# The first five weight loads of a hybrid decoder layer, issued from ScalarE's queue beside SyncE's

## The chip, the cores and the metric

The kernel runs as one program on 8 cores of one Trainium2 chip. The metric is the device time of the slowest core, in microseconds (us), and a kernel's time is the median of its runs. The engines are called PE (TensorE), DVE (VectorE), ACT (ScalarE), POOL (GpSimd) and SP (SyncE). SP does nothing but issue DMAs here. A profile shows one execution of its own.

## The reference, cut to what matters

One residual layer: a pre-RMSNorm, one wide input projection whose columns feed two groups of heads, sparse attention with a top-k indexer in one and a gated linear recurrence in the other, an output projection, and a final norm.

```python
h = rms_norm(x, mix_norm)                      # 528 tokens (16 meta + 512) x 1024
proj = einsum('btd,de->bte', h, w_in)          # w_in: 1024 x 4680 columns, all float32
aq, ak, av, ag, iq, ik, iw, hq, hf, hi, hg = split_columns(proj)
o_attn = sparse_attention(...)                 # indexer scores, top 128 of 512 keys, softmax
o_hgrn = hgrn2(hq, hf, hi, lower_bound)        # chunkwise recurrence, values are hi
y = h + einsum('bte,ed->btd', mixed, w_out)
```

The change touches only how the inputs of the very first projection, `hi` (512 columns), reach the chip's memory.

## The kernel before

Each core holds all 528 tokens but finishes 64 of them. The projection is computed group by group, and a group is 512 columns of `w_in`. The products are kept near float32 exactness by splitting both factors: a block of tokens `xT[k]` (128 of the 1024 rows of the transposed tokens, 264 KB) becomes `hT_hi[k]` on ACT and `hT_lo[k]` on DVE, a chunk of weights `w_raw` becomes `w_hi` on ACT (the very first on DVE) and `w_lo` on DVE or POOL, and each product takes three matmuls, hi by hi (line 1190), hi by low weights (1193) and low tokens by hi weights (1196).

The order of everything is written out by hand, in one table for each engine. A queue or an engine goes through its table strictly in order.

- `PE_PLAN` begins with 12 warm-up matmuls on ones, and then has steps such as `hi 3 1`: token tile 3, block k = 1 of group `hi`. The prediction writes such a step as (3,1). The order is (3,0), (1,0), (3,1), (0,0), (0,1), (2,0), (1,1), (2,1), (0,2), and so on; (2,5) is the first step with block 5 and (0,6) the first with block 6. Each step is three matmuls of 512 columns.
- `ACT_PLAN` has `hT k` (line 696, waits for `xT[k]` and for the gains `mix_g`) and `high hi q` (line 706, waits for chunk q). Its order is hT 0, high hi 1, hT 1, hT 2, high hi 2, hT 3, high hi 3, hT 4, hT 5, high hi 4, hT 6.
- `DVE_PLAN` begins high hi 0, lo hi 0, hT 0, lo hi 1, hT 1.
- `SP_PLAN` lists the loads. Group `hi` comes in five chunks: 0 and 1 hold one block each (256 KB), 2, 3 and 4 hold two (512 KB). A load waits only if its slot in `w_raw` was used before; there are 12 slots, so the first twelve loads wait for nothing.

Besides SP's, ACT has a DMA queue. Before the change it carries `mix_g` (4 KB) at the start, and eight small copies later (line 830). ACT then waits for POOL's `s_p` and runs a small activation (line 677), ahead of which ACT's table is loaded.

Of the kernel before, what the change touches and what calls it, by code (L numbers as in the profile page):

```python
# [126 lines left out]
probT 3, pv 1, ag 1, pv 2, o1 0, pv 3, pv_own, ag 2-3, o1 1, asum, qT ag, o0 0, mixAT, o0 1-3, o1 2-3  # L127
"""
ACT_PLAN = """
hT 0, high hi 1, hT 1, hT 2, high hi 2, hT 3, high hi 3, hT 4, hT 5, high hi 4, hT 6, norm 4, hT 7, norm 3  # L130
high ikw 0, out hi 1, norm 0, norm 1, out hi 4, high hf 2, norm 2, high hf 0, out hi 2, out hi 3, out hi 0, R 0
R 1, high hf 1, out iq, ikT, high hf 3, qT iq, kiT, high ak 0, floor, high ak 1, index 0, index 1, spread 0
index 2, index 3, summed, spread 1, high ak 2, high ak 3, spread 2, out hq, spread 3, qT hq, logs, kdT 0, kdT 1
kdT 2, kdT 3, qexp, decays, high av 1, out ak 0 0, out ak 0 1, high av 0, out ak 1 0, S, out ak 1 1, kswap 0
out aq, out ak 2 0, out ak 2 1, hout, out ak 3 0, high av 2, ksplit 0, ksplit 1, high av 3, out ak 3 1, kswap 1
qT aq, biases, out av 0, ksplit 2, ksplit 3, out av 1, out hg, score 0, score 1, qT hg, score 2, score 3, out av 2
probT 0, probT_own, probT 1, probT 2, out av 4, out av 3, probT 3, attn, out ag, qT ag, low 0, final 0, low 1
final 1
"""
DVE_PLAN = """  # L140
high hi 0, lo hi 0, hT 0, lo hi 1, hT 1, hT 2, lo hi 2, hT 3, lo hi 3, hT 4, hT 5, lo hi 4, hT 6, hT 7, lo ikw 0
# [11 lines left out]
krope 1, hnorm, lo av 2, lo av 3, krope 2, krope 3, asum, final 0, final 1  # L153
"""
SP_PLAN = """
xT 0, w hi 0, w hi 1, xT 1, ident, xT 2, w hi 2, xT 3, w hi 3, xT 4, x 4, admit, xT 5, w hi 4, xT 6, xT 7, x 3
w iq 3, w ikw 0, w iq 0, x 0, w hf 2, x 1, w hf 0, w iq 1, x 2, w iq 2, tables, w hf 1, w hq 0, w hq 1, w hf 3
w hg 2, w hq 2, w ak 1, w hq 3, w aq 0, w ak 0, w hg 1, pad, w ak 3, rotations, w ak 2, w o0 3, w av 0, w aq 1
w av 1, w o0 1, w aq 2, w aq 3, w ag 3, w av 2, w av 3, w hg 0, w o1 3, w hg 3, w o0 2, w ag 0, w ag 1, residual
w o1 1, w o0 0, w o1 2, w o1 0, w ag 2  # L160
"""


# [16 lines left out]
ON_PE, ON_ACT, ON_DVE, ON_POOL, ON_SP = (steps_of(p) for p in (PE_PLAN, ACT_PLAN, DVE_PLAN, POOL_PLAN, SP_PLAN))  # L180


def of(steps, *kinds):
    return [s for s in steps if s[0] in kinds]

CHUNKS = [s[1:] for s in of(ON_SP, "w")]
PROJ = of(ON_PE, "proj")
FIRST_K = [s[1:4] for s in PROJ if s[4] == 0]  # L190
LAST_K = [s[1:4] for s in PROJ if s[4] == last_step(s[1])]
# [26 lines left out]
RAW_SLOT, RAW_TURN, RAW_FORMER = slots_of(LOADED, CHUNKS)  # L218
HIGH_SLOT, HIGH_TURN, HIGH_FORMER = slots_of(SPLIT, [c for c in CHUNKS if c[0] not in PLAIN])


FIRST = [c for c in CHUNKS if len(CHUNK_KS[c[0]][c[1]]) == 1]
WHOLE = [c for c in CHUNKS if c not in FIRST and c[0] != "ikw"]

# [44 lines left out]
def hymba_layer(nc, tokens, tokens_t, w_first, w_chunks, w_ik, mix_g, idx_g, idx_b, attn_g, lb_logits, hgrn_g, final_g,  # L269
                t_kcos, t_ksin, t_slot, t_own, t_admit, t_pad, t_kept, t_ident, t_fold, out):  # L270
    with ExitStack() as ctx:
# [9 lines left out]
        with ExitStack() as r:  # L281
            xT = sb("xT", [P, KC, NT], where=r)
# [10 lines left out]
        probT_own = sb("probT_own", [OWN, PAIRS, P])  # L293
# [25 lines left out]
        attn = sb("attn", [P, PAIRS, P])  # L319
# [28 lines left out]
        with ExitStack() as r:  # L348
            probT = sb("probT", [P, 2, 512], where=r)
# [10 lines left out]
        with ExitStack() as r:  # L360
            ikT = sb("ikT", [IKW, SEQ], where=r)
# [144 lines left out]
        def raw(c):  # L506
            return w_raw[:, RAW_SLOT[c], 0:width(c)]
# [33 lines left out]
        @block.sync  # L541
        def _(sp):
            def load(to, source, done):
                sp.dma_start(to, source).then_inc(done, 16)

            for step in ON_SP:
                kind = step[0]
                if kind == "x":
                    t = step[1]
                    c0, r = TILES[t]  # L550
                    n = norms.index(t)
                    if n >= XS:
                        sq.wait(sp, norms[n - XS])
                    load(x_t[0:r, n % XS, :], tokens[c0:c0 + r, :], s_x[t])
                    if t == OWNT:
                        load(x_t[OWN:P, n % XS, :], tokens[c0:c0 + r, :], s_x[t])
                elif kind == "xT":
                    load(xT[:, step[1], :], tokens_t[step[1]], s_xT[step[1]])
                elif kind == "w":
                    c = step[1:]  # L560
                    wait_used(sp, RAW_FORMER[c])
                    source = w_ik if c[0] == "ikw" else w_first[c[1]] if c in FIRST else w_chunks[WHOLE.index(c)]
                    load(raw(c), source, s_loaded[RAW_SLOT[c]])
                elif kind == "ident":
                    load(ident[:], t_ident, s_ident)
                elif kind == "tables":
                    load(logits, lb_logits, s_logits)
                    for e in range(2):
                        load(kept_f32[e * OWN:(e + 1) * OWN, :, :], t_kept, s_kept)
                    load(idx_gb[:, 0, :], idx_g.broadcast_to([P, 64]), s_ik)  # L570
                    load(idx_gb[:, 1, :], idx_b.broadcast_to([P, 64]), s_ik)
                    load(slot_rot[:], t_slot, s_ik)
                    load(own_rot[:], t_own, s_ownrot)
                    load(fold[:], t_fold, s_fold)
                elif kind == "pad":
                    load(pad[:], t_pad.broadcast_to([P, OWN0]), s_pad)
                elif kind == "admit":
                    load(admit[:], t_admit, s_admit)
                    load(gain_a, attn_g, s_gains)
                    load(gain_h, hgrn_g, s_gains)  # L580
                elif kind == "rotations":
                    load(kcos[:], t_kcos, s_krot)
                    load(ksin[:], t_ksin, s_krot)
                elif kind == "residual":

                    for j in range(4):
                        k_done.wait(sp, j)
# [78 lines left out]
        def _(act):  # L666
# [808 lines left out]
```

## Time and profile before

| | |
|---|---|
| time, median of 3 runs (lowest to highest) | 188.07 us (187.5 to 192.4) |
| profiled execution, its own time | 182.83 us |
| its span, first to last instruction, slowest core | 180.6 us (core 7) |
| spans of the 8 cores | 178.6 to 180.6 us |
| PE busy on core 7 | 168.3 us, 93% |
| ACT busy, DVE busy | 76.5 us (42%), 102.4 us (57%) |
| DMA moved, mean | 30.61 MB, 170 GB/s |

The profile's times count from the first instruction of a core. Its own time of 182.83 us is 2.2 us more than its span, and lies 5.2 us below the median of the runs. So single executions differ by more than a few microseconds, and a part of the kernel can be read only within one execution.

### The profile page before, as it was taken

The numbers are of one execution on the slowest core, as the hardware profiler recorded it, in microseconds if no ns is written. First come the engines' busy times: TensorE is split into PE (matmuls) and PEld (weight loads), VectorE is DVE, ScalarE is ACT, GpSimd is POOL, SyncE is SP. The second block draws the span as 40 slices with busy tenths as digits, with TensorE's granted clock in tenths as the row PEclk, the third lists the DMA queues.
The fourth block names the chain that finished last, engine by engine and source line by source line (L and its number), as shares of the span: only waits on it lengthen the run. The fifth ranks groups of instructions, "written<-read, shape, count | busy, mean of one in ns | idle before, by whom it ended". The sixth has DMA issues, their size and how long they took to land.

```text
span 180.6 us, 2899 instructions; the slowest of 8 cores (178.6 to 180.6 us)
## 1 busy us (share of the span) xinstructions
PE 168.3 (93%) x1082; PEld 128.0 (71%) x1082; DVE 102.4 (57%) x214; ACT 76.5 (42%) x131; POOL 36.8 (20%) x44
## 2 busy tenths in 40 slices
PE   6689999999999999999999999999899999999930
PEld 5357787654599699979889799798665688664400
DVE  1556153026567388999979975951998140012361
ACT  3363295268250763474793103182042433253051
POOL 0000009701030310440009101586500000001030
PEclk9978999999999999999999999999999999999997
DMA  4998999999999570098303251319100997430002
GB/s 130 209 314 223 307 357 328 347 259 381 318 338 198 172 200 4 0 325 256 120 0 120 64 169 32 118 19 320 41 0 12 318 220 269 127 109 0 0 0 58
DMA packets 10957, 30.61 MB, mean 170 GB/s; under 512 B 2224, under 2 KB 2864, under 8 KB 10944
## 3 DMA queue, kind: packets, MB, share of 16 engines
q1 hardware_dynamic: 10672, 30.17, 55.2%
q10 hardware_dynamic: 272, 0.27, 0.7%
q8 instruction: 8, 0.13, 0.3%
q14 instruction: 5, 0.04, 0.1%
HBM read 29.90 MB, written 0.26 MB: 167 GB/s over the span
## 4 chain that ended last, share of the span: by engine, by line
PE 82%; DVE 5%; DMA 4%; issue 2%; ACT 2%; ACTq 1%; POOL 1%; SPq 1%; POOLq 0%
PE psum L1190 18%; PE psum L1196 17%; PE psum L1193 17%; PE psum L1212 14%; DMA xT<-tokens_t 4%; PE psum L1186 3%; PE psum L1309 2%; PE psum L1256 2%; PE psum L1342 2%; PE psum L1258 2%; ACTq L830 1%; PE psum L1358 1%; DVE work L1051 1%; DVE top L1048 1%; PE psum L1408 1%
## 5 line engine op out<-in xcount | busy, mean ns | idle before, releaser
L1190 PE MATMUL psum<-hT_hi,w_hi 128*128 128x264 f32 (+1 forms) x136 | 40.8, 300 | 0.0
L1196 PE MATMUL psum<-hT_hi,w_lo 128*128 128x264 f32 (+1 forms) x136 | 39.6, 291 | 0.0
L1193 PE MATMUL psum<-hT_lo,w_hi 128*128 128x264 f32 (+1 forms) x136 | 39.5, 290 | 0.0
L1190 PE MATMUL psum<-w_hi,hT_hi 128*128 128x512 f32 (+1 forms) x64 | 26.0, 407 | 2.2 <-ACT hT_hi L696 1.9
L1190 PEld LDWEIGHTS psum<-hT_hi,w_hi 128*128 128x128 f32 (+1 forms) x136 | 25.2, 185 | 3.9 <-issue 1.8
L1196 PE MATMUL psum<-w_hi,hT_lo 128*128 128x512 f32 (+1 forms) x64 | 26.0, 407 | 0.3 <-DVE hT_lo L911 0.2
L1193 PEld LDWEIGHTS psum<-hT_lo,w_hi 128*128 128x128 f32 (+1 forms) x136 | 25.3, 186 | 0.9
L1193 PE MATMUL psum<-w_lo,hT_hi 128*128 128x512 f32 (+1 forms) x64 | 25.8, 404 | 0.0
L1196 PEld LDWEIGHTS psum<-hT_hi,w_lo 128*128 128x128 f32 (+1 forms) x136 | 25.2, 185 | 0.7
L517 DVE TENSOR_TENSOR w_lo<-w_raw,w_hi 128x1024 fp32r<-128x1024 f32 (+2 forms) x13 | 15.4, 1181 | 9.6 <-ACT w_hi L706 9.6
L706 ACT ACTIVATE w_hi<-w_raw 128x1024 fp32r<-128x1024 f32 (+2 forms) x17 | 17.0, 1006 | 8.5 <-DMA w_raw<-w_chunks 3.5
L1212 PE MATMUL psum<-w_raw,hT_plain 128*64 128x512 f32 x80 | 20.2, 608 | 0.0
L517 POOL TENSOR_TENSOR w_lo<-w_raw,w_hi 128x1024 fp32r<-128x1024 f32 x5 | 11.9, 2395 | 24.0 <-ACT w_hi L706 24.0
L1190 PEld LDWEIGHTS psum<-w_hi,hT_hi 128*128 128x128 f32 (+1 forms) x64 | 11.8, 185 | 5.7 <-ACT hT_hi L696 2.3
L1196 PEld LDWEIGHTS psum<-w_hi,hT_lo 128*128 128x128 f32 (+1 forms) x64 | 11.7, 183 | 4.5 <-DVE hT_lo L911 1.1
L1193 PEld LDWEIGHTS psum<-w_lo,hT_hi 128*128 128x128 f32 (+1 forms) x64 | 11.8, 184 | 3.4 <-DVE w_lo L517 0.5
L1048 DVE MAX8 top<-work 64x8 f32<-64x512 f32 x16 | 10.9, 682 | 0.3
L1051 DVE MATCH_REPLACE8 work<-top,work 64x512 f32<-64x512 f32 x16 | 10.7, 668 | 0.0
L911 DVE SCALAR_TENSOR_TENSOR hT_lo<-xT,small,hT_hi 128x528 fp32r<-128x528 f32 x8 | 6.1, 767 | 5.3 <-ACT hT_hi L696 5.3
L650 POOL TENSOR_TENSOR k_swap<-k_swap,ksin 128x528 f32<-128x528 f32 x4 | 5.7, 1443 | 16.2 <-DMA k_swap<-k_raw 16.2
L696 ACT ACTIVATE hT_hi<-xT,small 128x528 fp32r<-128x528 f32 x8 | 5.9, 735 | 7.1 <-DMA xT<-tokens_t 5.2
L1212 PEld LDWEIGHTS psum<-w_raw,hT_plain 128*64 128x64 f32 x80 | 4.5, 136 | 5.3 <-issue 3.8
(193 smaller groups left out, 248.4 us busy)
## 6 DMA issues: line engine op xcount, KB each, us to landing
w_raw<-w_chunks SPq DMA_DIRECT2D x43, 512.0 KB, 8.0
xT<-tokens_t SPq DMA_DIRECT2D x8, 264.0 KB, 9.3
x_t<-tokens SPq DMA_DIRECT2D x3, 512.0 KB, 13.6
w_raw<-w_first SPq DMA_DIRECT2D x2, 256.0 KB, 4.6
x_t<-tokens SPq DMA_DIRECT2D x2, 256.0 KB, 9.6
x_t<-tokens SPq DMA_DIRECT2D x1, 320.0 KB, 12.8
w_raw<-w_ik SPq DMA_DIRECT2D x1, 288.0 KB, 10.5
kcos<-t_kcos SPq DMA_DIRECT2D x1, 264.0 KB, 4.1
```

Of the source, the lines that this page charges most:

```text
L517: return eng.tensor_tensor(low_part(c), raw(c), high_part(c).bitcast(F32), ALU.subtract)
L650: pool.tensor_tensor(k_swap[:, j, :], k_swap[:, j, :], ksin[:], ALU.mult).then_inc(k_sin.sem, 1)
L696: act.activation(hT_hi[:, k, :], xT[:, k, :], ACT.Copy, scale=gain_x[:, k:k + 1]).then_inc(hhi.sem, 1)
L706: act.activation(high_part(c), raw(c), ACT.Copy).then_inc(whi.sem, 1)
L911: dve.scalar_tensor_tensor(out=hT_lo[:, k, :], in0=xT[:, k, :], scalar=gain_x[:, k:k + 1], in1=hT_hi[:, k, :].bitcast(F32), op0=ALU.mult, ...
L1048: last_round = mark(dve.max(top8[:], work[:]))
L1051: last_round = mark(dve.match_replace(work[:], top8[:], work[:], TAKEN))
L1186: ins = pe.transpose(b[0:c, w * i:w * i + r], src, ident[0:r, 0:r])
L1190: pe.matmul(dst, a_hi, m_hi, start=first, stop=False)
L1193: pe.matmul(dst, a_hi, m_lo, start=False, stop=False)
L1196: return pe.matmul(dst, a_lo, m_hi, start=False, stop=last)
L1212: ins = pe.matmul(bank(banks(u), u)[lanes, :], a, raw(c)[:, e * 512:(e + 1) * 512], start=first, stop=last)
```

## The change

The five loads `w hi 0` to `w hi 4` leave SP's table and head ACT's. ACT issues them right behind `mix_g`, ahead of its table load and of everything else. The order of the other loads on SP stays. Slots, semaphores and the plans of PE, DVE and POOL stay as they were.

```diff
 ACT_PLAN = """
-hT 0, high hi 1, hT 1, hT 2, high hi 2, hT 3, high hi 3, hT 4, hT 5, high hi 4, hT 6, norm 4, hT 7, norm 3
+w hi 0, w hi 1, w hi 2, w hi 3, w hi 4, hT 0, high hi 1, hT 1, hT 2, high hi 2, hT 3, high hi 3, hT 4, hT 5
...
 SP_PLAN = """
-xT 0, w hi 0, w hi 1, xT 1, ident, xT 2, w hi 2, xT 3, w hi 3, xT 4, x 4, admit, xT 5, w hi 4, xT 6, xT 7, x 3
+xT 0, xT 1, ident, xT 2, xT 3, xT 4, x 4, admit, xT 5, xT 6, xT 7, x 3, w iq 3, w ikw 0, w iq 0, x 0, w hf 2, x 1
...
-CHUNKS = [s[1:] for s in of(ON_SP, "w")]
+CHUNKS = [s[1:] for s in of(ON_ACT, "w") + of(ON_SP, "w")]
...
+        def load_weights(eng, c):
+            wait_used(eng, RAW_FORMER[c])
+            source = w_ik if c[0] == "ikw" else w_first[c[1]] if c in FIRST else w_chunks[WHOLE.index(c)]
+            eng.dma_start(raw(c), source).then_inc(s_loaded[RAW_SLOT[c]], 16)
...
             act.dma_start(gain_x, mix_g).then_inc(s_gain, 16)
+            for step in of(ON_ACT, "w"):
+                load_weights(act, step[1:])
             act.wait_ge(s_p, 1)
             act.activation(spare, mhalf[:, 0:1], ACT.Copy)
```

What stands on SP's queue at the start of the program, before the change (`w_first` are chunks 0 and 1 of `hi`, `w_chunks` the later ones, `x_t` the untransposed tokens that the norms need):

```order
L544 DMA xT<-tokens_t 128x528
L544 DMA w_raw<-w_first 128x512 x2
L544 DMA xT<-tokens_t 128x528
L544 DMA ident<-t_ident 128x128
L544 DMA xT<-tokens_t 128x528
L544 DMA w_raw<-w_chunks 128x1024
L544 DMA xT<-tokens_t 128x528
L544 DMA w_raw<-w_chunks 128x1024
L544 DMA xT<-tokens_t 128x528
L544 DMA x_t<-tokens 64x1024 x2
```

The same place after it:

```order
L548 DMA xT<-tokens_t 128x528 x2
L548 DMA ident<-t_ident 128x128
L548 DMA xT<-tokens_t 128x528 x3
L548 DMA x_t<-tokens 64x1024 x2
L548 DMA admit<-t_admit 64x512
```

The second block of tokens is now SP's second load instead of its fourth, and nothing stands between the blocks but `ident` and, ahead of block 5, `x_t` and `admit` with two small ones.

ACT's own stream at the start of the program, before:

```order
L675 DMA small<-mix_g 128x8
L677 ACT_TABLE_LOAD
L677 ACTIVATE small<-small 128x1
L696 ACTIVATE hT_hi<-xT,small 128x528
L706 ACTIVATE w_hi<-w_raw 128x512
L696 ACTIVATE hT_hi<-xT,small 128x528 x2
```

And after:

```order
L676 DMA small<-mix_g 128x8
L517 DMA w_raw<-w_first 128x512 x2
L517 DMA w_raw<-w_chunks 128x1024 x3
L680 ACT_TABLE_LOAD
L680 ACTIVATE small<-small 128x1
L699 ACTIVATE hT_hi<-xT,small 128x528
L709 ACTIVATE w_hi<-w_raw 128x512
L699 ACTIVATE hT_hi<-xT,small 128x528 x2
```

Five issues now stand ahead of ACT's table load and of its first conversion.

## Rows read from the trace of the kernel before

**Rows 1.** Spans and mean granted TensorE clock of three of the eight cores.

```profile
core 0: 179.8 us, clock 0.992
...
core 4: 178.8 us, clock 0.988
...
core 7: 180.6 us, clock 0.984
```

**Rows 2.** The page, busy time of each engine, share of the span.

```profile
PE 168.3 (93%) x1082; PEld 128.0 (71%) x1082; DVE 102.4 (57%) x214; ACT 76.5 (42%) x131; POOL 36.8 (20%) x44
```

**Rows 3.** Core 7 by stages: busy us per engine, then PEclk, DMA share, GB/s.

```profile
0.00:4.50 4.50, 3.06 (x8) 2.45 (x9) 0.48 (x1) 1.51 (x3) 0.29 (x5) 1.00 0.46 131
4.50:9.00 4.50, 3.13 (x12) 1.65 (x10) 2.49 (x4) 1.43 (x3) 0.00 (x0) 1.00 0.92 208
9.00:13.50 4.50, 3.69 (x11) 2.57 (x12) 2.39 (x3) 3.17 (x4) 0.00 (x0) 0.74 0.97 313
```

**Rows 4.** Core 7, timeline of ACT: start us, us, instruction, idle before it and releaser.

```profile
1.16 1.28 ACT L677 ACT_TABLE_LOAD   x1 [1.16 <-PEq L1471]
2.46 0.20 ACT L677 ACTIVATE small<-small 128x1 f32<-128x1 f32 x1
4.48 0.74 ACT L696 ACTIVATE hT_hi<-xT,small 128x528 fp32r<-128x528 f32 x1 [1.81 <-DMA small<-mix_g]
7.21 0.63 ACT L706 ACTIVATE w_hi<-w_raw 128x512 fp32r<-128x512 f32 x1 [2.00 <-DMA w_raw<-w_first]
8.91 0.73 ACT L696 ACTIVATE hT_hi<-xT,small 128x528 fp32r<-128x528 f32 x1 [1.07 <-DMA xT<-tokens_t]
...
20.32 0.74 ACT L696 ACTIVATE hT_hi<-xT,small 128x528 fp32r<-128x528 f32 x1 [3.15 <-DMA xT<-tokens_t]
22.32 1.06 ACT L706 ACTIVATE w_hi<-w_raw 128x1024 fp32r<-128x1024 f32 x1 [1.26 <-DMA w_raw<-w_chunks]
```

**Rows 5.** Core 7, issues on the two DMA queues in the first 7 us.

```profile
0.72 0.41 ACTq L675 DMA_DIRECT2D small<-mix_g  x1
0.73 0.39 SPq L544 DMA_DIRECT2D xT<-tokens_t  x1
...
1.18 0.89 SPq L544 DMA_DIRECT2D w_raw<-w_first  x2
...
2.10 0.43 SPq L544 DMA_DIRECT2D xT<-tokens_t  x1
...
4.47 0.78 SPq L544 DMA_DIRECT2D w_raw<-w_chunks  x1
...
5.30 1.72 SPq L544 DMA_DIRECT2D xT<-tokens_t  x1
```

**Rows 6.** Core 7, timeline of DVE: the first conversion of weights and its low part.

```profile
4.80 0.43 DVE L932 CAST w_hi<-w_raw 128x512 fp32r<-128x512 f32 x1 [3.41 <-DMA w_raw<-w_first]
5.26 0.69 DVE L517 TENSOR_TENSOR w_lo<-w_raw,w_hi 128x512 fp32r<-128x512 f32 x1
```

**Rows 7.** Core 7, timeline of PE: first matmuls of steps (3,1) and (2,5).

```profile
9.70 0.46 PE L1190 MATMUL psum<-w_hi,hT_hi 128*80 128x512 f32 x1 [1.86 <-ACT hT_hi L696]
...
22.78 0.39 PE L1190 MATMUL psum<-w_hi,hT_hi 128*128 128x512 f32 x1
```

**Rows 8.** Core 0, timeline of PE: step (3,1), step (2,5), and the step behind it.

```profile
9.53 0.46 PE L1190 MATMUL psum<-w_hi,hT_hi 128*80 128x512 f32 x1 [1.54 <-ACT hT_hi L696]
...
21.12 0.50 PE L1190 MATMUL psum<-w_hi,hT_hi 128*128 128x512 f32 x1
...
22.26 0.40 PE L1190 MATMUL psum<-w_hi,hT_hi 128*128 128x512 f32 x1
```

**Rows 9.** Core 0, timeline of ACT: hT 5, and the conversion of chunk 4.

```profile
20.33 0.74 ACT L696 ACTIVATE hT_hi<-xT,small 128x528 fp32r<-128x528 f32 x1 [2.77 <-DMA xT<-tokens_t]
22.11 1.06 ACT L706 ACTIVATE w_hi<-w_raw 128x1024 fp32r<-128x1024 f32 x1 [1.04 <-DMA w_raw<-w_chunks]
```

**Rows 10.** Core 4, timeline of PE: first matmul of step (2,5).

```profile
20.87 0.39 PE L1190 MATMUL psum<-w_hi,hT_hi 128*128 128x512 f32 x1
```

More of the change, by code:

```diff
@@ L129 @@
 ACT_PLAN = """
-hT 0, high hi 1, hT 1, hT 2, high hi 2, hT 3, high hi 3, hT 4, hT 5, high hi 4, hT 6, norm 4, hT 7, norm 3
[L131 to L138, printed above, removed]
+w hi 0, w hi 1, w hi 2, w hi 3, w hi 4, hT 0, high hi 1, hT 1, hT 2, high hi 2, hT 3, high hi 3, hT 4, hT 5
+high hi 4, hT 6, norm 4, hT 7, norm 3, high ikw 0, out hi 1, norm 0, norm 1, out hi 4, high hf 2, norm 2, high hf 0
+out hi 2, out hi 3, out hi 0, R 0, R 1, high hf 1, out iq, ikT, high hf 3, qT iq, kiT, high ak 0, floor, high ak 1
+index 0, index 1, spread 0, index 2, index 3, summed, spread 1, high ak 2, high ak 3, spread 2, out hq, spread 3
+qT hq, logs, kdT 0, kdT 1, kdT 2, kdT 3, qexp, decays, high av 1, out ak 0 0, out ak 0 1, high av 0, out ak 1 0, S
+out ak 1 1, kswap 0, out aq, out ak 2 0, out ak 2 1, hout, out ak 3 0, high av 2, ksplit 0, ksplit 1, high av 3
+out ak 3 1, kswap 1, qT aq, biases, out av 0, ksplit 2, ksplit 3, out av 1, out hg, score 0, score 1, qT hg
+score 2, score 3, out av 2, probT 0, probT_own, probT 1, probT 2, out av 4, out av 3, probT 3, attn, out ag, qT ag
+low 0, final 0, low 1, final 1
 """
@@ L155 @@
 SP_PLAN = """
-xT 0, w hi 0, w hi 1, xT 1, ident, xT 2, w hi 2, xT 3, w hi 3, xT 4, x 4, admit, xT 5, w hi 4, xT 6, xT 7, x 3
[L157 to L160, printed above, removed]
+xT 0, xT 1, ident, xT 2, xT 3, xT 4, x 4, admit, xT 5, xT 6, xT 7, x 3, w iq 3, w ikw 0, w iq 0, x 0, w hf 2, x 1
+w hf 0, w iq 1, x 2, w iq 2, tables, w hf 1, w hq 0, w hq 1, w hf 3, w hg 2, w hq 2, w ak 1, w hq 3, w aq 0, w ak 0
+w hg 1, pad, w ak 3, rotations, w ak 2, w o0 3, w av 0, w aq 1, w av 1, w o0 1, w aq 2, w aq 3, w ag 3, w av 2
+w av 3, w hg 0, w o1 3, w hg 3, w o0 2, w ag 0, w ag 1, residual, w o1 1, w o0 0, w o1 2, w o1 0, w ag 2
 """
@@ L559, in _ @@
                 elif kind == "w":
[L560 to L563, printed above, removed]
+                    load_weights(sp, step[1:])
                 elif kind == "ident":
```

## The prediction, made before the changed kernel ran

> **What bounds the kernel now.** First the spans of the cores, then the busy shares, then the start of the program by stages, then the start row by row. The slowest core is busy on PE for 168.3 us of 180.6, 93% [rows 2], so PE in the order of its table is the bound, and the time falls only where PE stands still or runs at its lower clock. The stages show where that is: PE is busy for 3.06, 3.13 and 3.69 us of the first three stretches of 4.5 us, and in the third the mean granted clock is 0.74 [rows 3]. The gap is at step (3,1). It starts at 9.70 us after 1.86 us of idle time, released by ACT's hT_hi [rows 7]. That is hT 1, which runs from 8.91 for 0.73 us, and itself waited for the block xT 1 [rows 4]. This block was the fourth load on SP's queue, issued at 2.10 us [rows 5], and so took 6.8 us to arrive.
>
> The issue is not what makes it late. One takes 0.39 to 0.45 us, the two of `w_first` together 0.89 [rows 5], while the transfers keep the 16 DMA engines busy for 0.92 and then 0.97 of the time in the second and third stretch, though with 208 GB/s in one and 313 in the other [rows 3]. The queue is ahead of the data.
>
> How far does a shift at the start reach? Step (2,5) starts at 22.78 us on core 7 and at 20.87 on core 4 [rows 7, 10], 1.91 us apart, and their spans differ by 1.8 us [rows 1]. I take the shift at (2,5) as reaching the end in full.
>
> **The issues, part by part.** Five issues leave SP. SP fills its queue faster than it empties, so nothing behind them comes sooner by that. On ACT they stand ahead of the table load. At 0.45 us each, with the short gaps between them 0.47, the six issues (with the gains) end near 0.72 + 6 x 0.47 = 3.5 us. The table load of 1.28 us and the small activation of 0.20 follow [rows 4], so hT 0 can start near 5.1 us, where it started at 4.48. That is 0.6 us later, and behind it on ACT stand high hi 1 and hT 1. The cover is the data itself: high hi 1 waits for chunk 1 until 7.21 us [rows 4], and PE's warm-up with its first two steps ends before the next data is there in any case. I price the five issues at 0, and at up to 0.6 us if the data came at once.
>
> **The order of arrival.** Two queues now feed the same 16 engines, which were the limit with one. No row shows two loaded queues side by side, so I bound the sharing. Taken row for row (each load is 128 rows, and ACT's chunks of 512 KB have rows twice as long), the pairs are xT 1 with chunk 0, ident with chunk 1, xT 2 with chunk 2, xT 3 with chunk 3, xT 4 with chunk 4. Taken byte for byte, the first pairs stay nearly the same and chunks 2 to 4 come somewhat later. What each load has in front of it, itself included, in KB by the sizes of the loads:
> - chunk 0: 520 before, 784 after;
> - xT 1: 1040 before, 784 after;
> - chunk 1: 776 before, 1104 after (1040 by bytes);
> - chunk 2 and chunk 3: 1880 and 2656, before and after;
> - xT 5: 3826 before, 4338 after, since chunk 4 (512 KB) now arrives ahead of it;
> - chunk 4: 4338 before, 3432 after; xT 6 and xT 7: 4602 and 4866, unchanged.
>
> To turn KB into time I read the arrivals of before on core 7: 776 KB at about 7.2 us, 1040 at 8.9 and 4338 at 22.3 [rows 4], 520 at 4.8 [rows 6].
>
> The Trainium skill, page "DMA: Bandwidth & Descriptors", section "Queues, rings and completion order", says that each DMA engine takes turns between its queues, a packet at a time; no run here shows it yet. By it the sharing would be close to my row-for-row one, and the sum would not change.
>
> **Step (3,1).** xT 1 gets ahead of chunk 1, but ACT's order is high hi 1, then hT 1, and chunk 1 now shares with xT 1 and arrives with 1104 KB, near 9.0 us. So high hi 1 runs from 9.0 to 9.7 (0.63 us), hT 1 to 10.45 (0.73), and (3,1) starts near 10.5, where it started at 9.70: **0.8 us later**. The conversion of chunk 1, which used to lie in the wait for xT 1, now stands behind the last arrival. At the very start chunk 0 comes near 7.2 instead of 4.8 us; with 0.43 us of cast and 0.69 of the low part [rows 6] the first two steps run from about 7.7 to 10, so they just fit in front. On core 0 it is the same: (3,1) moves from 9.53 [rows 8] to about 10.3.
>
> **Step (2,5).** On core 0 this step already meets its data: it takes 1.14 us, from 21.12 to 22.26 [rows 8], where three matmuls take 0.70, since hT 5 starts at 20.33 as xT 5 lands [rows 9]. After the change xT 5 has 4338 KB in front of it, what chunk 4 had, which landed at 22.11 on core 0 [rows 9]. So hT 5 ends near 22.9, the low part on DVE near 23.7, and the next step starts near 24.0 instead of 22.26: 1.7 us later. The 0.8 us from (3,1) are inside this, since PE would arrive at 21.9 and wait. Core 0's span of 179.8 becomes 181.5. On core 7 PE is already late at this step (22.78, through its stretch at the lower clock). xT 5 would land at 22.3 there [rows 4], hT 5 would end at 23.1, and PE arrives at 23.6 with the low clock or 22.1 without it, so core 7 gets 0.7 to 0.8 us later, 181.4. Core 4 would be near 179.6. The later blocks have what they had in front, and PE reaches them later, so they add nothing.
>
> **Sum.** The slowest core goes from 180.6 to 181.5 us, +0.9. With a little for a second core that falls to the lower clock, as PE now stands still for longer on all of them before (3,1), I take **+1.0 us**. On the profiled execution's own 182.83 us that is 183.8, and on the median of 188.07 it is **189.1 us**, 0.5% slower. The mean granted clock of 0.74 in one stretch of 4.5 us [rows 3] is worth about half of the part at the lower clock, some 1.2 to 1.7 us; where PE waits at (2,5) anyway, a part of it is absorbed.
>
> **Rival 1, the early rate rises: faster.** The second stretch moves only 208 GB/s while the engines are busy for 0.92 of it, the third 313 [rows 3]. If that low rate comes from one queue's handling of one load after another, a second queue overlaps it. 1104 KB would arrive near 7 instead of 9 us, (3,1) would start at 8.5, and core 7 would gain up to 1.7 us at (2,5), where xT 5 comes 2 us sooner than I have it. Core 0 gains only 0.3, since it meets xT 5 there in any case, and it becomes the slowest: 179.5, that is -1.1, or 187.0 us. If the stretch at the lower clock also goes everywhere, other cores gain more but core 0 decides. Against it: a busy share of 0.92 says that the engines had work throughout. The Trainium skill, same page, section "Issuing engines are not separate DMA queues", says that issuing from several engines saves only the time to issue. By that rule alone nothing of this gain would come.
>
> **Rival 2, nothing moves.** If loads on the two queues finish so that chunk 1 and xT 5 land when they did, because the slowest of the 16 engines decides and not the order, the time stays at 188.1 us within 0.4.
>
> **Rival 3, ACT is held in its issues: slower by much.** SP's ninth issue takes 0.78 and its tenth 1.72 us [rows 5], when eight or nine loads are in flight. So there is a limit, and nothing shows whether each queue has its own. If it is common, both queues reach it near 2.6 us, and ACT's fourth and fifth load wait for landings, with the table load and hT 0 behind them. With the last issue ending near 7.6, hT 0 starts at 9.1, high hi 1 and hT 1 follow, and (3,1) comes at 11.4, +1.7; PE stands still from the end of the warm-up to 9.9 and likely falls to the lower clock on all cores, +1.5. Core 0 would end at 183.0, +2.4 on the slowest, 190.5 us. If ACT has to wait for two landings more, until 9.3, it is +4.1, 192.2. From a last issue at about 9 us on the kernel is slower by more than 2%.
>
> **How the numbers follow.** The forecast of 189.1 gets 0.50 (its own range 188.3 to 190.6), rival 1 0.22, rival 2 0.10, rival 3 0.18, of which about half beyond 2%. A difference of 2%, 3.8 us, is about what a measurement of this kernel can tell from none, as its runs lie between 187.5 and 192.4. Rival 1's bound is 3 us (PE's whole 1.86 us and most of the lower clock), so more than 2% faster needs noise besides. Hence 0.05 faster, 0.84 the same, 0.11 slower. The range of 8 in 10 reaches from rival 1 with its gain somewhat larger to rival 3 up to near its end: 185.8 to 192.0.
>
> **What the changed profile would show.** Right: ACT's six issues take about 0.45 us each, hT 0 starts near 5.1, high hi 1 is released by chunk 1 near 9 us and hT 1 starts right behind it without idle time, (3,1) starts near 10.5, and on core 0 step (2,5) waits for hT 5. Wrong: hT 1 still ends an idle time released by xT 1; chunk 1 lands before 8 us (rival 1); an issue of ACT's over 1 us (rival 3). The number is wrong if the first 9 us move clearly more than 1.5 MB, or if a shift at (2,5) is taken up further on.

## The result, and the profile after

| | before | after |
|---|---|---|
| first comparison, median (lowest to highest) | 187.78 us (183.27 to 192.4), 4 runs | 189.66 us (187.94 to 190.81), 4 runs |
| ratio of the times, 95% interval | | 1.0295 [1.0233, 1.0357] |
| second comparison, another chip | 184.44 us, 23 runs | 185.09 us, 12 runs; 1.0056 [1.0011, 1.0101] |
| third comparison, another chip | 186.37 us, 11 runs | 184.74 us, 6 runs; 1.0073 [0.9999, 1.0147] |
| profiled execution, own time / slowest span | 182.83 / 180.6 us | 189.06 / 185.2 us |

The first comparison says 3% slower, where 0.5% was forecast. The two later ones, with more runs, say 0.6 and 0.7%. The ratios compare fast runs alone, without those in which a die ran longer at a lower clock or which were over 1.5% above the fastest, so they can differ from the quotient of the medians, and the core medians below leave out cores with a mean clock under 0.95. The time is the slowest of eight cores, so one late core in eight makes it jump. The runs also list the span of every core, and the **median of all core spans of all runs** is far steadier. It is 179.3 us for the kernel before on the second and the third chip, and 181.5, 181.1 and 180.8 us for the changed kernel on the three chips. So the change costs a typical core 1.5 to 1.8 us, 0.8 to 1.0%, on the two chips that ran many of both.

Spans and mean granted TensorE clock of the changed kernel's cores, where [rows 1] had 178.8 to 180.6 us with clocks of 0.984 and above:

```profile
core 0: 181.8 us, clock 0.978
...
core 4: 181.3 us, clock 0.977
core 5: 185.2 us, clock 0.975
...
core 7: 180.5 us, clock 0.977
```

The page, which is of core 5, the slowest, has the busy times, and the clock and the transfers in 40 slices of 4.6 us:

```profile
PE 170.4 (92%) x1082; PEld 129.4 (70%) x1082; DVE 103.6 (56%) x214; ACT 75.9 (41%) x131; POOL 37.5 (20%) x44
...
PEclk9969999999999999999999999999799999999997
DMA  6799999989997370095303241346000699430002
GB/s 122 219 303 255 247 328 326 340 220 316 334 319 285 76 288 4 8 334 225 117 0 113 73 158 29 117 138 231 0 0 5 202 262 311 134 116 0 0 0 57
```

PE did the same matmuls in 170.4 us instead of 168.3 [rows 2]. The line of the clock shows two stretches at the lower clock, a 6 in the third slice and a 7 at 130 us. The first two slices move 122 and 219 GB/s, where the same slices of the kernel before moved 130 and 209 on core 7, so the early rate has not risen.

Core 0's ACT at the start (start us, us, instruction, idle before it and its releaser), against [rows 4] and [rows 5]:

```profile
0.72 0.41 ACTq L676 DMA_DIRECT2D small<-mix_g  x1
1.17 0.94 ACTq L517 DMA_DIRECT2D w_raw<-w_first  x2
2.13 1.59 ACTq L517 DMA_DIRECT2D w_raw<-w_chunks  x3
3.75 1.28 ACT L680 ACT_TABLE_LOAD   x1 [3.75 <-issue]
...
5.16 0.72 ACT L699 ACTIVATE hT_hi<-xT,small 128x528 fp32r<-128x528 f32 x1
8.98 0.63 ACT L709 ACTIVATE w_hi<-w_raw 128x512 fp32r<-128x512 f32 x1 [3.11 <-DMA w_raw<-w_first]
9.52 0.72 ACT L699 ACTIVATE hT_hi<-xT,small 128x528 fp32r<-128x528 f32 x1
```

The six issues take 0.41 to 0.62 us each (1.59 for the three of 512 KB), hT 0 starts at 5.16, high hi 1 is released by chunk 1 at 8.98, and hT 1 follows without idle time. That much is as forecast. Core 0's DVE, against [rows 6]:

```profile
8.24 0.43 DVE L935 CAST w_hi<-w_raw 128x512 fp32r<-128x512 f32 x1 [6.86 <-DMA w_raw<-w_first]
8.71 0.69 DVE L521 TENSOR_TENSOR w_lo<-w_raw,w_hi 128x512 fp32r<-128x512 f32 x1
```

And core 0's PE, from the warm-up through (3,0), (1,0) and (3,1) to the return of the clock, against [rows 8]:

```profile
2.46 4.42 PE L1281 MATMUL psum<-hT_own 128*128 128x512 f32 x10
8.82 0.44 PE L1193 MATMUL psum<-w_hi,hT_hi 128*80 128x512 f32 x1 [1.94 <-DVE w_hi L935]
...
10.65 0.63 PE L1193 MATMUL psum<-w_hi,hT_hi 128*128 128x512 f32 x1
...
11.93 0.63 PE L1193 MATMUL psum<-w_hi,hT_hi 128*80 128x512 f32 x1
...
13.21 0.55 PE L1193 MATMUL psum<-w_hi,hT_hi 128*128 128x512 f32 x1
13.59 0.39 PE L1196 MATMUL psum<-w_lo,hT_hi 128*128 128x512 f32 x1
```

The idle time has moved from in front of (3,1) to in front of the very first product, where PE stands 1.94 us until DVE's cast of chunk 0. From 10.1 us on, a matmul of 512 columns takes 0.63 us instead of 0.39 for about 3.4 us: the granted clock is at the lower of its two levels, 1.2 instead of 2.4 GHz. The same stages as [rows 3], on core 0 after:

```profile
0.00:4.50 4.50, 3.06 (x7) 2.49 (x8) 0.48 (x1) 0.74 (x1) 0.29 (x5) 1.00 0.53 103
4.50:9.00 4.50, 2.56 (x7) 1.47 (x5) 0.72 (x2) 1.38 (x4) 0.00 (x0) 1.00 0.88 245
9.00:13.50 4.50, 4.08 (x10) 2.60 (x10) 2.81 (x5) 2.46 (x4) 0.00 (x0) 0.62 0.97 293
```

Before, one core of the eight had such a stretch in its first 16 us (core 7, [rows 3]). Now five have (0, 1, 3, 5 and 7). In the table below, this count stands for each kernel's profiled execution, beside the mean start of four steps over the eight cores, read from PE's timelines. The last column is to be compared within a chip. The second chip ran the kernel before, the changed kernel again, the arrival order on one queue, chunk 0 on SP and the changed kernel with 18 warm-ups. The third ran the changed kernel for the third time, the issues behind the table load, and the last two rows. Chunk 0 late and chunk 4 early ran on a fourth chip, where the kernel before had 179.4 [179.2, 180.1].

| kernel | (3,0) | (3,1) | (2,5) | (0,6) | cores with an early low stretch | median core span of all runs [95%] |
|---|---|---|---|---|---|---|
| before | 6.23 | 9.35 | 21.14 | 24.72 | 1 | 179.3 [179.2, 179.5] |
| changed kernel, first | 7.83 | 10.63 | 22.49 | 26.16 | 5 | 181.5 [181.4, 181.8] |
| again | 7.66 | 10.33 | 22.26 | 25.89 | 4 | 181.1 [180.8, 181.3] |
| third | 7.62 | 10.38 | 22.52 | 26.18 | 4 | 180.8 [180.5, 181.0] |
| arrival order on one queue | 7.64 | 10.30 | 22.41 | 26.09 | 5 | 180.6 [180.5, 180.8] |
| before, chunk 0 late | 7.49 | 10.27 | 22.00 | 25.46 | 4 | 179.9 [179.6, 180.3] |
| before, chunk 4 early | 6.51 | 9.05 | 21.94 | 26.25 | 0 | 180.4 [180.0, 180.8] |
| changed, chunk 0 on SP | 7.17 | 10.31 | 24.54 | 28.00 | 2 | 182.1 [182.0, 182.8] |
| changed, 18 warm-ups | 7.95 | 10.18 | 21.67 | 25.27 | 0 | 180.4 [180.1, 180.8] |
| changed, issues behind the table load | 7.88 | 10.71 | 22.65 | 26.23 | 4 | 181.2 [180.6, 181.4] |
| before, 18 warm-ups | 7.70 | 9.24 | 20.82 | 24.38 | 0 | 179.4 [179.2, 179.8] |
| before, tokens first | 6.29 | 9.12 | 20.80 | 24.26 | 0 | 179.4 [179.2, 180.1] |

What is late at (0,6) stays late to the end. From the start of that step to the end of the span it is 154.3 to 154.7 us on five of the eight cores of the kernel before and on 14 of the 24 in the changed kernel's three profiles; the others take 154.8 to 160.7 us. The section on k_lo tells what holds some of them up.

The table also lets the loss at (0,6) be split. In the first profile of the changed kernel the five cores with the low stretch start (0,6) at 26.74 us on the mean, the three without it at 25.18, and the seven without it in the kernel before at 24.50. So the later arrivals alone cost 0.7 us, and a core with the low stretch loses up to 1.6 us more. Up to, since chunk 0 also landed later on those five (7.0 to 8.2 us) than on the other three (6.3 to 6.7).

### The profile page after: what moved, and what is told of

Its sections match the earlier page's. It is cut to its first block, busy times and chain, and to the rows that moved or that the text cites. A ratio compares the mean times of both kernels' runs of the same rounds, so it can differ in the third digit from the quotient of the medians.

```text
span 185.2 us, 2899 instructions; the slowest of 8 cores (180.0 to 185.2 us)
## 1 busy us (share of the span) xinstructions
PE 170.4 (92%) x1082; PEld 129.4 (70%) x1082; DVE 103.6 (56%) x214; ACT 75.9 (41%) x131; POOL 37.5 (20%) x44
## 4 chain that ended last, share of the span: by engine, by line
PE 70%; DMA 14%; SPq 4%; DVE 3%; issue 2%; ACT 2%; ACTq 1%; POOL 1%; POOLq 0%; DVEq 0%
PE psum L1193 15%; PE psum L1199 14%; PE psum L1196 14%; PE psum L1215 11%; DMA xT<-tokens_t 8%; DMA w_raw<-w_chunks 6%; SPq L548 4%; PE psum L1189 3%; PE psum L1312 2%; PE psum L1345 2%; PE psum L1259 2%; PE psum L1261 2%; ACTq L833 1%; PE psum L1361 1%; PE psum L1411 1%
## 5 line engine op out<-in xcount | busy, mean ns | idle before, releaser
L1196 PE MATMUL psum<-w_lo,hT_hi 128*128 128x512 f32 (+1 forms) x64 | 26.4, 412 | 0.2 <-DVE w_lo L521 0.2
L521 POOL TENSOR_TENSOR w_lo<-w_raw,w_hi 128x1024 fp32r<-128x1024 f32 x5 | 12.0, 2401 | 24.3 <-ACT w_hi L709 24.3
L651 POOL TENSOR_TENSOR k_swap<-k_swap,ksin 128x528 f32<-128x528 f32 x4 | 6.4, 1613 | 14.5 <-DMA k_swap<-k_raw 14.5
## 6 DMA issues: line engine op xcount, KB each, us to landing
x_t<-tokens SPq DMA_DIRECT2D x2, 256.0 KB, 15.3
```

Source lines behind the costliest of these rows:

```text
L651: pool.tensor_tensor(k_swap[:, j, :], k_swap[:, j, :], ksin[:], ALU.mult).then_inc(k_sin.sem, 1)
L1196: pe.matmul(dst, a_hi, m_lo, start=False, stop=False)
```

## The experiments

### The same kernel again, twice

No edit. The question is how much of the 3% is the kernel's.

> The changed kernel once more, as the yardstick of this set. Theory A (the loss is a later start of group hi on every core, plus TensorE's clock falling between 8 and 14 us on most cores, plus a late wait near 128 us on some cores that comes and goes): ratio to before 1.01 to 1.03, in the profile at least four cores with a stretch at the lower clock before 15 us, step (0,6) on average 1.0 to 2.0 us later than before, and the late long wait for k_lo on 0 to 4 cores. Rival (the late wait is part of the change): the late wait again on three cores or more and never in the kernel before.

> The changed kernel a third time. The first comparison (four runs) gave a ratio of 1.0295, the second (twelve) 1.0056. Theory A: the cores' median span is 181.1 us within 0.4 again, 1.8 us over the kernel before, and the ratio of times lies near 1.01, since a few late cores set the time of both kernels. Rival (the first comparison was the true one): median span over 182.5 us, ratio over 1.02.

Measured: 1.0056 [1.0011, 1.0101] and 1.0073 [0.9999, 1.0147], with core medians 1.8 and 1.5 us above before's. The first comparison had four runs on each side, and each of the changed kernel's four had a slowest core of 185.2 to 188.3 us beside a core median of 181.5. The part that comes again is 0.6 to 0.7% of the time, less than the 1 to 3% that was expected of the first repeat. The core medians explain about 1.2 of the 3%. In the one run of the four that was profiled, the rest is a late core (core 5, 185.2 us) and 1.6 us more outside the spans than in the profile before; what made the slowest cores of the other three runs late is not known.

### Is it the queue, or the order in which the loads arrive?

All loads stay on SP's queue, in the order in which they land in the changed kernel:

```diff
-xT 0, w hi 0, w hi 1, xT 1, ident, xT 2, w hi 2, xT 3, w hi 3, xT 4, x 4, admit, xT 5, w hi 4, xT 6, xT 7, x 3
+xT 0, xT 1, w hi 0, ident, w hi 1, xT 2, w hi 2, xT 3, w hi 3, xT 4, w hi 4, x 4, admit, xT 5, xT 6, xT 7, x 3
```

> The kernel before with all loads on SP, but in the order in which they arrive in the changed kernel: xT 0, xT 1, hi 0, ident, hi 1, xT 2, hi 2, xT 3, hi 3, xT 4, hi 4, then x 4, admit, xT 5. Nothing is issued by ACT. Theory A (the order of arrival does it): within 1% of the changed kernel, w_hi 0 not before 7 us, the lower clock before 15 us on at least four cores. Rival (the second queue or ACT's issues do it): within 0.5% of the kernel before, no early stretch at the lower clock on most cores.

Measured: 1.0075 [1.0032, 1.0119], 184.76 us, median core span 180.6, 1.3 us above before. All four step times are within 0.2 us of those of the changed kernel's repeat on the same chip, and five cores have the early low stretch. So the order of arrival brings most of the loss without a second queue and without an issue on ACT. The changed kernel stood at 181.1 on this chip; the 0.5 us between them is hardly clear of the intervals, the ratios (1.0056 and 1.0075) don't show it, and its cause, if it has one, stays open.

Then the two halves of that order alone, both on SP. Chunk 0 late:

```diff
-xT 0, w hi 0, w hi 1, xT 1, ident, xT 2,
+xT 0, xT 1, w hi 0, ident, w hi 1, xT 2,
```

> The kernel before, with xT 1 ahead of chunk 0 of hi and ident ahead of chunk 1 on SP; w hi 4 stays behind xT 5. It is the other half of the order. Theory A: the first step starts at 7 to 8 us, (3,1) at 9.8 to 11, about half of the cores show a stretch at the lower clock before 15 us, median span +0.8 to +1.5 us. Rival (the clock does not follow from the late start): median span no more than +0.5 us and a share of cores below 0.983 as in the kernel before (7%).

And chunk 4 ahead of xT 5:

```diff
-xT 4, x 4, admit, xT 5, w hi 4, xT 6,
+xT 4, w hi 4, x 4, admit, xT 5, xT 6,
```

> The kernel before, with w hi 4 moved up on SP to stand behind xT 4, ahead of x 4, admit and xT 5; nothing else moves and ACT issues nothing. It is the half of the order that delays xT 5. Theory A (start and xT 5 both cost, the start most): (3,1) as before, xT 5 lands about 1.5 us later, step (2,5) waits on most cores, (0,6) 0.3 to 1.7 us later, median span of all cores +0.4 to +1.0 us, few cores (under 15%) with a clock mean below 0.983. Rival (the start alone costs): median span within 0.2 us of the kernel before.

Measured: 185.42 us and median core span 179.9 (+0.5) for chunk 0; 193.59 us and 180.4 (+1.0) for chunk 4. The times of the kernel before reach from 183.2 to 200.2 us on this chip, so only the core spans say something. Core 4 of the first, PE:

```profile
2.46 3.60 PE L1278 MATMUL psum<-hT_own 128*128 128x512 f32 x10
7.63 0.43 PE L1190 MATMUL psum<-w_hi,hT_hi 128*80 128x512 f32 x1 [1.58 <-DVE w_hi L932]
...
9.46 0.63 PE L1190 MATMUL psum<-w_hi,hT_hi 128*128 128x512 f32 x1
```

Core 5 of the second, PE at step (2,5), and ACT's hT 5 in the next fence:

```profile
20.88 0.39 PE L1196 MATMUL psum<-w_hi,hT_lo 128*128 128x512 f32 x1
23.22 0.50 PE L1190 MATMUL psum<-w_hi,hT_hi 128*128 128x512 f32 x1 [1.95 <-ACT hT_hi L696]
...
24.83 0.63 PE L1193 MATMUL psum<-w_lo,hT_hi 128*128 128x512 f32 x1
```

```profile
22.43 0.74 ACT L696 ACTIVATE hT_hi<-xT,small 128x528 fp32r<-128x528 f32 x1 [6.23 <-DMA xT<-tokens_t]
```

Each half makes its own wait, and each wait can bring the lower clock behind it: at 8.3 us on this core of the first, at 25.1 and 24.3 us on cores 1 and 5 of the second, which end at 183.6 and 183.0 us. In the second, step (2,5) takes 1.14 us or more on all eight cores, and PE waits more than 0.2 us in front of it on seven.

The costs, +0.5 and +1.0, add up to roughly the +1.3 of both together, but the +0.5 is not clear of noise, as its interval overlaps that of the kernel before. It is also under the +0.8 to +1.5 that was expected: the median core sees little of a low stretch that only half of the cores have. In its profile the four cores with the stretch start (0,6) at 26.2 us, the four without it at 24.8. The expectation that the start would cost the most was wrong; the later xT 5 cost at least as much.

### ACT's issues

The loads are issued behind ACT's table load and its small activation instead of ahead of them:

```diff
             act.dma_start(gain_x, mix_g).then_inc(s_gain, 16)
-            for step in of(ON_ACT, "w"):
-                load_weights(act, step[1:])
             act.wait_ge(s_p, 1)
             act.activation(spare, mhalf[:, 0:1], ACT.Copy)
+            for step in of(ON_ACT, "w"):
+                load_weights(act, step[1:])
```

> The changed kernel with ACT's five issues moved behind its table load and its small activation, so that the table is there at 2.7 us and chunk 0 is issued at 2.7 instead of 1.2 us. It asks for the 0.5 us by which the changed kernel's median span lies over the one-queue kernel of the same order (181.1 against 180.6). Theory A (the data decides, not ACT's time at the start): chunk 0 lands later by up to 1 us, the first step starts later, median span 181.1 or up to 1 us more. Rival (the issues ahead of the table cost the 0.5 us): median span 180.6 or less.

Measured: 1.012 [1.0006, 1.0234], 187.16 us, median core span 181.2 beside 180.8 of the changed kernel on the same chip. Core 1, ACT:

```profile
1.17 1.28 ACT L678 ACT_TABLE_LOAD   x1 [1.17 <-PEq L1474]
1.23 0.87 ACTq L517 DMA_DIRECT2D w_raw<-w_first  x2
...
3.85 0.73 ACT L699 ACTIVATE hT_hi<-xT,small 128x528 fp32r<-128x528 f32 x1 [1.19 <-DMA small<-mix_g]
8.16 0.63 ACT L709 ACTIVATE w_hi<-w_raw 128x512 fp32r<-128x512 f32 x1 [3.57 <-DMA w_raw<-w_first]
```

The queue issues while the table load runs, so chunk 0 is issued at 1.23 us and not at 2.7, as was expected. hT 0 starts 1.3 us sooner, and nothing comes of it, since the next conversion waits 3.57 us for chunk 1. That agrees with a price of 0 for the five issues.

### Chunk 0 back on SP

```diff
-w hi 0, w hi 1, w hi 2, w hi 3, w hi 4, hT 0, high hi 1, hT 1,
+w hi 1, w hi 2, w hi 3, w hi 4, hT 0, high hi 1, hT 1,
...
-xT 0, xT 1, ident, xT 2,
+xT 0, w hi 0, xT 1, ident, xT 2,
```

> The changed kernel with chunk 0 of hi back on SP, behind xT 0; ACT issues chunks 1 to 4. Theory A (chunk 0 arriving at 6.3 to 8.2 us instead of 4.2 to 5.5 leaves PE idle behind the warm-up, and the clock falls): the first step starts near 6.5 us as before, the early stretch at the lower clock is gone from most cores, and about 1.5 us of the loss comes back, ratio 1.000 to 1.010. Rival (ACT's issues, or the later xT 5): no more than 0.3 us comes back.

Measured: 1.0182 [1.0122, 1.0242], 186.99 us, median core span 182.1: 1.0 us worse than the changed kernel on the same chip, where 1.5 us were expected to come back. Core 0, ACT:

```profile
14.77 0.73 ACT L699 ACTIVATE hT_hi<-xT,small 128x528 fp32r<-128x528 f32 x1 [5.01 <-DMA xT<-tokens_t]
15.41 1.04 ACT L709 ACTIVATE w_hi<-w_raw 128x1024 fp32r<-128x1024 f32 x1
```

And its PE:

```profile
16.60 0.47 PE L1193 MATMUL psum<-w_hi,hT_hi 128*128 128x512 f32 x1 [2.04 <-ACT w_hi L709]
17.76 0.50 PE L1196 MATMUL psum<-w_lo,hT_hi 128*128 128x512 f32 x1 [0.70 <-DVE w_lo L521]
...
19.38 0.63 PE L1193 MATMUL psum<-w_hi,hT_hi 128*128 128x512 f32 x1
```

The first step does come sooner (7.17 us on the mean, where 6.5 was expected), and the early low stretch is left on two cores. But every load on SP is now one load further back, and ACT's chunks are one further ahead: xT 2 has 2904 KB landed in front of it, itself included, where it had 1880. Step (0,2), which needs it, starts at 15.75 to 16.94 us, where it stood at 14.1 to 16.8 in the changed kernel, and two cores fall to the lower clock behind that wait, at 17.7 and 18.6 us. The sharing rule of the prediction would have told this, had it been applied to this experiment too.

### The clock behind the warm-up

Eighteen warm-up matmuls instead of twelve, in the changed kernel and then in the kernel before:

```diff
-warm 12,
+warm 18,
```

> The changed kernel with 18 warm-up matmuls in place of 12. Six more at 0.23 to 0.43 us reach to 7.9 or 9 us, where the first step starts at 6.9 to 8.8 now. Theory A (the idle time behind the warm-up brings the lower clock): fewer cores with an early stretch at it, step (0,6) 0.5 to 1.5 us sooner on those, ratio 0.5 to 1% lower than the changed kernel's. Rival (the data alone sets it): same time as the changed kernel or slower by what the warm-up overruns.

> The kernel before with 18 warm-up matmuls instead of 12. It asks if the longer warm-up, which took 0.7 us off the changed kernel's median span, helps here too. Theory A: here the first step starts at 5.6 to 6.7 us and PE waits 0.6 to 1.9 us ahead of (3,1), so the warm-up mostly fills idle time, the few early stretches at the lower clock go, and the median span stays within 0.3 us of 179.3. Rival (the longer warm-up pushes the first steps past the arrival of xT 1): median span +0.5 us or more. Its profile also shows how often the long k_lo comes with the order of before: theory 0 or 1 core of 8.

Core 0 of the changed kernel with 18, PE:

```profile
2.46 5.20 PE L1281 MATMUL psum<-hT_own 128*128 128x512 f32 x16
8.45 0.43 PE L1193 MATMUL psum<-w_hi,hT_hi 128*80 128x512 f32 x1 [0.79 <-DVE w_hi L935]
...
10.76 0.39 PE L1193 MATMUL psum<-w_hi,hT_hi 128*80 128x512 f32 x1
```

Chunk 0 comes just as late, but PE stands still for 0.79 us in front of it instead of 1.94, and no core falls to the lower clock near there. Step (2,5) starts 0.6 to 0.9 us sooner than in the changed kernel's profiles, and the median core span is 180.4, which is 0.7 us less than the changed kernel's on the same chip. The 1.1 us that still lie between it and the kernel before come without any low stretch at the start, from the later arrivals. The ratio is 1.0131 [1.0071, 1.0192] (187.14 us, 6 runs), where 0.5 to 1% less than the changed kernel's 1.0056 was expected. The slowest core of its profile, 186.6 us, is late by a lower clock at 51 us and a long k_lo; the six runs don't tell if all are set by such cores. In the kernel before, 18 warm-ups change nothing that can be measured: 1.0006 [0.9881, 1.0131], 185.27 us, median core span 179.4. There chunk 0 is early, and six more matmuls delay (3,0) to 7.70 us, all in front of a wait.

### A late core at 130 us

Three cores of the changed kernel's profile (2, 4 and 5) lose time far from the change. Core 2, DVE:

```profile
126.61 1.81 DVE L1130 TENSOR_TENSOR k_lo<-k_raw,k_hi 128x528 fp32r<-128x528 f32 x1
```

POOL, on the same core:

```profile
126.44 3.17 POOL L651 TENSOR_TENSOR k_swap<-k_swap,ksin 128x528 f32<-128x528 f32 x2 [2.48 <-DMA k_swap<-k_raw]
```

And PE, which waits for k_lo:

```profile
128.48 0.39 PE L1193 MATMUL psum<-k_hi,q_hi 128*128 128x264 f32 x1 [1.89 <-DVE k_lo L1130]
...
129.31 0.39 PE L1193 MATMUL psum<-w_hi,hT_hi 128*128 128x512 f32 x1
129.54 0.56 PE L1196 MATMUL psum<-w_lo,hT_hi 128*128 128x512 f32 x1
129.90 0.63 PE L1199 MATMUL psum<-w_hi,hT_lo 128*128 128x512 f32 x1
```

The same operation takes 0.68 us on core 0 (128.55 us), where POOL's product starts behind it (130.06). To test it, POOL's second pair of products waits for `k_lo`, in the changed kernel and in the kernel before:

```diff
                     pool.wait_ge(s_rot, 2)
+                    if j >= 2:
+                        k_done.wait(pool, 0)
                     pool.tensor_tensor(k_swap
```

> The changed kernel in which POOL waits with the sine products of the second half of the keys (krope 2 and 3) until DVE has taken the first low part k_lo. Theory B (k_lo takes 1.8 instead of 0.7 us only where POOL's product runs beside it, and the clock falls behind the wait): k_lo 0.68 us on all eight cores, PE's wait 0.75 us on all, no stretch at the lower clock near 130 us, the upper quarter of the core spans 0.5 to 1.5 us lower than the changed kernel's (181.7), median nearly unchanged. Rival (the long k_lo has another cause): 1.8 us still on some core.

> The kernel before with the same wait on POOL. Theory B: the collision is rare here (at most 7% of cores fall below a mean clock of 0.983), so median span as before, 179.3 us, and time within 0.5%; the POOL products start 0.1 to 0.5 us later at most and nobody waits for them. Rival (the added wait delays the key rotation that follows): the biases or score steps later, spans +0.3 us or more.

Core 2 of the changed kernel with that wait, DVE and then POOL:

```profile
126.31 0.68 DVE L1132 TENSOR_TENSOR k_lo<-k_raw,k_hi 128x528 fp32r<-128x528 f32 x1
```

```profile
127.16 1.34 POOL L653 TENSOR_TENSOR k_swap<-k_swap,ksin 128x528 f32<-128x528 f32 x1 [3.50 <-DVE k_lo L1132]
```

With the wait, k_lo takes 0.68 us on all eight cores of both kernels, and in the changed kernel PE waits 0.75 us instead of 1.89 on every core and no low stretch stands near 130 us. So POOL's product is shown as the cause of the long k_lo. A stretch at the lower clock behind it is less certain: it followed 7 of the 12 long k_lo in all profiles, and none of the short ones was followed by one. The share of the time isn't shown: the times are 188.11 and 199.26 us beside 199.19 of before, and the median core spans 181.1 and 179.8, where the same kernels without the wait had 180.8 to 181.5 and 179.4. The upper quarter of the changed kernel's core spans was to start 0.5 to 1.5 us below 181.7 and starts at 182.4.

Whether k_lo is hit depends on when four small copies land. POOL, which waits for them, starts its product 4.6 to 6.7 us after the first is issued, while k_lo always starts 5.04 us after it. The long k_lo came in the profiles of kernels with either order: on three cores of the first changed kernel, two of its repeat and none of its third profile, on four with the issues behind the table load, one each with 18 warm-ups in the changed kernel, chunk 0 late and tokens first, and on none of the others, the kernel before among them. So I can't say that the change makes it more frequent.

Another such event came in both kernels, as on core 2 of the changed kernel's repeat, whose span was 186.3 us. Two stretches, with PEclk, DMA share and GB/s at the end of the row:

```profile
36.00:45.00 9.00, 9.00 (x42) 4.63 (x41) 4.12 (x8) 6.10 (x11) 0.74 (x2) 1.00 0.58 162
45.00:50.00 5.00, 2.65 (x15) 1.76 (x13) 0.00 (x0) 0.00 (x0) 0.00 (x0) 1.00 0.90 281
```

And PE's wait at its end:

```profile
52.11 1.27 PE L1215 MATMUL psum<-w_raw,hT_plain 128*64 128x512 f32 x4 [4.46 <-ACT rows L738]
```

The transfers fall to 162 GB/s, and PE waits 4.46 us. The profile of the kernel before with 18 warm-ups has a stretch at the lower clock at the same place (49.8 us) on its core 3 (183.3 us). The cause stays open.

### A version from the findings

If the order of arrival matters, the tokens of blocks 5 to 7 should go ahead of the loads for the norms. On the kernel before:

```diff
-xT 4, x 4, admit, xT 5, w hi 4, xT 6, xT 7, x 3
+xT 4, xT 5, w hi 4, xT 6, xT 7, x 4, admit, x 3
...
-high hi 4, hT 6, norm 4, hT 7, norm 3
+high hi 4, hT 6, hT 7, norm 4, norm 3
```

> A version meant to beat both: the kernel before with xT 5, hi 4, xT 6 and xT 7 ahead of x 4 and admit on SP, and hT 7 ahead of norm 4 on ACT; all loads on SP. xT 5 gets 640 KB less in front of it. Theory A: xT 5 lands near 18 us, hT 5 no longer holds step (2,5) on any core, median span 0 to 0.5 us under the kernel before, time within 1%. Rival (norm 4 later delays the output of hi's fifth tile or the rstd row sums): R or out hi 4 wait, median span +0.3 us or more.

Measured: 1.0037 [0.9894, 1.0179], 189.15 us, median core span 179.4. xT 5 landed at 15.3 to 16.2 us, sooner than the 18 expected. Step (2,5) waits on no core any more (20.80 us on the mean instead of 21.14), and (0,6) starts 0.5 us sooner, yet the end doesn't: from (0,6) to the end it is now 155.0 us on the median core of the profile, where it was 154.6. With 18 warm-ups in the kernel before it is 155.5. What takes the gain up stays open. No version beat the kernel before.

## Why the prediction was right or wrong

**The bound and the issues: right.** No cost of the issues was found, and hT 0 started at 5.09 to 5.29 us, forecast 5.1. Rival 3 fell: ACT's six issues took 0.41 to 0.77 us each, the last of them ending by 3.9 us, while SP's issues just behind them took up to 1.6 us.

**The order of arrival: right at the start, off by 1 to 2 us at xT 5.** Row for row, xT 1 and chunk 0 should land together with 784 KB, near 7.2 us. They landed at 7.98 and 8.22 us on core 0, at 7.2 on the mean, and within 0.3 us of each other on every core. Chunk 1, forecast near 9.0, came at 7.8 to 9.6. xT 5 landed 1.8 us later than before on the mean of the cores, but at 20.0 to 22.5 us, and at 21.3 on core 7, where 22.3 was forecast. On core 0, for which 22.1 was forecast, it came no later than before, as ACT's hT 5 shows against [rows 9]:

```profile
20.43 0.74 ACT L699 ACTIVATE hT_hi<-xT,small 128x528 fp32r<-128x528 f32 x1 [2.46 <-DMA xT<-tokens_t]
```

The shared order at the start also agrees with the Trainium skill, page "DMA: Bandwidth & Descriptors", section "Queues, rings and completion order", by which an engine takes turns between its queues. Rival 1 fell, with 122 and 219 GB/s in the first two slices; the Trainium skill, same page, section "Issuing engines are not separate DMA queues", has it that issuing from several engines saves only the time to issue, and the trace agrees. Rival 2 fell too.

**Step (3,1): wrong in what it waits for, and later than forecast.** It was forecast 0.8 us late, at 10.5 on core 7 and 10.3 on core 0, and came at 11.16 and 11.93; on the mean of the cores it was 1.3 us late (0.98 and 1.03 in the two repeats). hT 1 was ready, and the first two steps did not "just fit in front" of it. The prediction had them from 7.7 to 10 us. On core 0 they began at 8.82, behind chunk 0 at 8.22, and took 3.1 us, where the three cores that stayed at 2.4 GHz took 2.4 to 2.6 us. Without the low stretch, then, the forecast length of 2.3 us was near.

**Step (2,5): the forecast wait came on three cores, and not on core 0, which the sum used.** On cores 2, 5 and 6 hT 5 holds the step, as forecast. Core 2, PE:

```profile
21.47 0.50 PE L1193 MATMUL psum<-w_hi,hT_hi 128*128 128x512 f32 x1 [0.24 <-ACT hT_hi L699]
...
22.61 0.39 PE L1193 MATMUL psum<-w_hi,hT_hi 128*128 128x512 f32 x1
```

On core 0 PE reached the step only at 23.80 us, with hT 5 ready since 21.2, because of the late start and the lower clock before it. The next step started at 24.49, forecast 24.0, and the span grew by 2.0 us, forecast 1.7. That these two come close is luck, as neither the late xT 5 nor the wait for hT 5, from which they were worked out, took place there. On core 7, which had the low stretch in both kernels, the step came at 22.51 (22.78 before) and the span is 180.5 (180.6 before), forecast 181.4.

**The step that failed: the clock, priced as "a little for a second core".** PE's wait had its place and length in the forecast: the first weights were to come 2.4 us later, with nothing to do behind the warm-up. But it was counted only against the time until (3,1), and the clock got 0.1 us in the sum. Four cores joined core 7 in the low stretch, and those that have it start (0,6) 1.6 us later than those that haven't, within the 1.2 to 1.7 us of the prediction's own estimate. The +0.9 of the sum's other part and the 0.1 for the clock stand against +1.5 to +1.8 on the median core, of which the 18 warm-ups take 0.7 back as the low stretches go. A clock that falls on five of eight cores, and on four in each repeat, is not an accident of one core but a cost of the edit. The 1.1 us left on that chip are the later arrivals, which the sum had at about their size, though not on the cores on which it put them.

**The number.** 189.1 us was forecast from a median of 188.07, and 189.66 was measured, inside the range. But the change of +0.5% was measured first as +3.0% and then as +0.6 and +0.7%, and the later two lie near the forecast although the clock's share in it was mis-sized: the slowest of eight cores, which the time goes by, is often late for other reasons in both kernels. The forecast was made from a median of three runs that lay 3.6 us above the later one of 23 runs (184.44), so its closeness to 189.66 says little. The first comparison's 3% is beyond the core medians' 1.2% (181.5 on that chip against 179.3 on the others); the rest is what four runs happened to have on their slowest cores, such as the long k_lo on core 5 in the profiled one.

## What to carry to other kernels

Before moving loads to a second queue, write down for every load how much lands ahead of it when both queues are served in turn; when the transfers and not the issues are the limit, a second queue is only another order, and one that nobody wrote out. Price every new idle time of PE twice, once as the wait and once as the stretch at the lower clock that may follow it, and count on how many cores it comes. Where the time is the slowest of eight cores, compare the medians of all core spans as well: they told 1 us apart where the times could not.

## What the runs showed of the hardware

- DVE's product of two operands from memory, 0.68 us alone, took 1.81 to 1.82 us when POOL's product had begun 0.06 to 0.45 us earlier; with POOL second, it stayed at 0.68, and POOL's first product took 1.74 us instead of 1.31 (the one-queue kernel, core 1: k_lo at 126.46, POOL at 126.59). In these rows the one that starts first keeps its time and the other is held up. The Trainium skill, page "SBUF — State Buffer", section "Who interferes with whom", says this of a DVE instruction with two inputs and a POOL instruction that reads the same memory, and these rows agree.
- In the changed kernel the five cores on which PE waited 1.37 to 2.08 us behind the warm-up ran 3.4 us at 1.2 GHz after it, and the other three, with 0.73 us or less, stayed at 2.4 GHz. But at the same place a wait of 1.05 us was also followed by the low stretch (the one-queue kernel, core 2), and one of 1.80 us was not (the changed kernel's repeat, core 7). So the length of the wait alone does not decide.
- Two queues with loads of 128 rows each, issued together, landed as if served row for row: 264 KB of tokens and 256 KB of weights within 0.3 us of each other on all eight cores, and the next such pair, 264 KB beside 512 KB (xT 2 and chunk 2), 0.2 us apart on four cores and 0.5 to 1.1 us on the other four.
